# Hybrid decoder layer on 8 cores: two weight quarters split earlier, four weight chunks together in one tile, and two gate products placed apart

## The chip, the cores and the metric

One Trainium2 chip, all 8 cores. Each core runs the same program on its own 64 of the 512 rows, and reads all the weights from its own HBM. No core waits for another. The metric is device microseconds of the slowest core.

## The reference

A decoder layer with width 2048 over 512 tokens, all float32. After an RMSNorm, one projection gives q, k, v for 8 attention heads and x, g for 8 recurrent heads. Only the parts that matter here:

```
proj = hn @ w_in                     # q, k, v, x, g: 1024 columns each
xc = causal_depthwise_conv(x, ...)   # 4 taps along the tokens
r, i = sigmoid(xc @ w_rgate), sigmoid(xc @ w_igate)    # per head, 128 x 128
h = scan(a(r), b(r, i, xc))          # along all tokens
y_lru = h * gelu(g)
y_attn = stick_breaking_attention(q, k, v)
m = concat(norm(y_attn), norm(y_lru)) @ w_out
out = x + ... swiglu_ffn(norm(x + norm(m)))
```

The recurrence needs x for all tokens, so every core computes x whole (8 tiles of 128 channels by 512 tokens). q and g are needed only for the core's own rows. The attention's scores are computed through q times w_k ("wide" in the code), and the values through weighted x, so k and v are never formed.

## The kernel before

**Order of transfers.** Nearly all of the 207 MB comes in chunks of 1 MB, [128, 2048] float32. SyncE (SP) issues them in one fixed order, `plan`, made by the calls of `use` at lines 76 to 119. A chunk goes to the slot that comes free first by the due times given there: 13 slots of `ring`, later also `late`, `wide` and two others. Before each issue SP waits for the semaphore that says that the slot's last holder was used (line 396 onwards). The due times choose slots only; what waits in the program are semaphores, and SP waits in line, so a chunk that waits holds back all behind it. In the x stage the plan is: w_x and x chunks in turn, q 0 and 1, gates, then w_x 4 to 7, q 2 to 7, g 0 to 7, k 0 to 7, out 9 to 15, two chunks of x rows, v 0, and so on. A w_x chunk is free when all four of its quarters have low parts (`wx_split`), a q, g or out chunk when TensorE has used it (`chunk_used`). Out 9, 10, 11 and 12 take the slots of g 4, 5, 6 and 7. Out 13 and 14 take those of k 0 and 1, and out 15 that of the gate weights, free when the last head's gate products are done. Out 2 takes the slot of out 9.

**x tiles.** A float32 product that is to be exact and fast is made from three products of fp32r parts (lines 436 to 438): high by high, high by low, low by high. ScalarE makes the high part of a quarter of w_x (`wx_part`, line 792 is its copy) and of a row block of x (`xT_part`), VectorE the low part (`wx_rest`, line 1049, and `xT_rest`, line 1059). There are four buffers for quarters of w_x, taken in turn (`wx_turn`); `wx_part` waits until TensorE has done the quarter tile that used the buffer before (`x_quarter`). Tiles 0 to 3 are done in four turns: first row blocks 0 to 3 of every tile, from w_x chunk 0 and x chunk 0, then blocks 4 to 7, from chunks 1, and so on. Quarter h = 4n + q is that of tile n in turn q. Tiles 4 to 7 are done one after another, each in two halves of 8 row blocks with 24 products (`later_tile`), and between the halves of some stand other products.

**Rows of q and g.** `own_rows` (line 498) multiplies the core's own 64 rows by a chunk: 8 records of matmul a chunk, accumulated in bank 6.

**Recurrent heads.** For head n: VectorE takes x tile n and makes `conv(n)` (lines 1069 to 1075), which gives `xc_ready`. TensorE makes two products with the gate weights (`gates(n)`, line 485) in banks 4 and 5. ScalarE makes the sigmoids (`gate_values`), decays and a root, VectorE the rest in `recur_in` and `recur_on`. There is a buffer of each kind for two heads.

**After tile 7.** TensorE makes `queries_wide(0)` (line 522): four units in banks 0, 1, 2 and 7 from k 0 and 1. ScalarE copies units 0 and 2 into `wide`, VectorE units 1 and 3 (`wide_rest`, line 1210). `turn_wide(kt)` (line 537) transposes four blocks into bank 3 or 6, ScalarE makes the high part (`wq_part`), VectorE the low part (`wq_rest`), and `scores(kt)` uses both. `turn_wide(1)` writes bank 6, which held g, so `g_scaled` is waited for. After `scores(0)` comes `queries_wide(1)`, whose first unit takes bank 4 and so waits for the last head's sigmoids (`ri_ready`). After 16 steps of scores come the softplus, `suffix`, and the products with out 9 to 15 (`rows_out`, line 602), then the weighted sums, the v and out products and the FFN, which is most of the bytes.

Of the kernel before, what the change touches and what calls it, by code (L numbers as in the profile page):

```python
# [15 lines left out]
ALU = mybir.AluOpType  # L16
# [5 lines left out]
HEADS = 8  # L22
# [22 lines left out]
def decoder_layer(nc, xT, x_rows, x_own, valid, col_gains, row_gains, lru_params, gate_w, w_x, w_q, w_k, w_g,  # L45
# [26 lines left out]
    def use(kind, numbers, start, each):  # L72
        for m, n in enumerate(numbers):
            plan.append((kind, n))
            due[kind, n] = start + each * (m + 1)
# [11 lines left out]
    use("q", [6, 7], 98, 1.8)  # L87
    use("wx", [7], 115, 1)
    use("g", range(4), 116.7, 1.7)
    use("g", range(4, 6), 131, 1.8)  # L90
    use("g", range(6, 8), 140.2, 1.8)
    use("k", range(2), 143.6, 1.9)
    use("k", range(2, 4), 153.5, 1.9)
    Z_START, U_START = 160, 223
# [23 lines left out]
    with ctx:  # L118
# [7 lines left out]
        bank = [z_ps[:, n, :] for n in range(3)]  # L126
# [14 lines left out]
        rstd_own = rstd_in[:, 4:5]  # L141
# [8 lines left out]
        g_sb = q_sb  # L150
# [95 lines left out]
        xc_ready = sem("xc_ready")  # L246
# [94 lines left out]
        for key in plan:  # L341
            kind, n = key
# [24 lines left out]
        def until_used(engine, *key):  # L367

            engine.wait_ge(*freed[key])
# [62 lines left out]
        def _(pe):  # L432
# [39 lines left out]
            def row_scales():  # L472
# [2 lines left out]
                pe.matmul(bank[7], ones_minus, diag[:, :, :].rearrange("p t n -> p (t n)"), start=True, stop=True)\  # L475
                    .then_inc(across_ready, 1)

            def gates(n):
                pe.wait_ge(xc_ready, n + 1)
                if n == 0:  # L480
                    await_chunk(pe, "gates", 0)
                else:
                    pe.wait_ge(ri_ready, 2 * n)
                for g in range(2):
                    mm = pe.matmul(bank[4 + g], gates_sb[:, n, g, :], xc[n % 2][:, :], start=True, stop=True)  # L485
                mm.then_inc(gates_ready, 1)

            def own_rows(kind, ps, chunks):


                for n in chunks:
                    await_chunk(pe, kind, n)
                    w = chunk(kind, n)
                    for k in range(2):
                        kt = 2 * n + k
                        for hp in range(2):
                            at = k * HALF_W + hp * NC
                            mm = pe.matmul(ps[hp * OWN:(hp + 1) * OWN, :], own[:, kt, :], w[:, at:at + NC],  # L498
                                           start=kt == 0, stop=kt == KT - 1)
                    mm.then_inc(chunk_used, 1)  # L500
# [26 lines left out]
            def turn_wide(kt):  # L527
                dc, k = divmod(kt, 4)
                if k == 0:

                    pe.wait_ge(wide_out_a, 2 * (dc + 1))
                    pe.wait_ge(wide_out_d, 2 * (dc + 1))
                if kt >= 2:
                    pe.wait_ge(wq_split, kt - 1)
                ps = bank[3 + kt % 2 * 3]
                for hh in range(HH):
                    mm = pe.transpose(ps[:, hh * P:(hh + 1) * P], wide[:, dc % 2, hh, k * P:(k + 1) * P],
                                      ident[:, :])
                mm.then_inc(wide_turned, 1)
# [109 lines left out]

            def between_halves():  # L650
                gates(6)
                own_rows("g", bank[6], range(4, 6))

            later_tile(7, between_halves)
            own_rows("g", bank[6], range(6, 8))

            pe.wait_ge(x_out, HEADS - 1)
            pe.wait_ge(qT_ready, 1)
            queries_wide(0)
            gates(7)  # L660
            pe.wait_ge(g_scaled, 1)
            turn_wide(0)
            for kt in range(KT):
                if kt + 1 < KT:
                    turn_wide(kt + 1)
                scores(kt)
                if kt == 0:
                    queries_wide(1)
                if kt == 5:
                    pe.wait_ge(gelu_ready, 1)  # L670
                    turn(bank[7], g_sb, HH, g_turned)
                if kt in (2, 6):
                    queries_wide(2 + kt // 4)
# [114 lines left out]
        def _(act):  # L788
# [5 lines left out]
            def wx_part(h):  # L794

                if h == 0:
                    act.wait_ge(first_quarter, 16)
                else:
                    await_chunk(act, "wx", h % 4 if h < 16 else h // 4)
                m = wx_turn[h]  # L800
                if m >= 4:
                    act.wait_ge(x_quarter, m - 3)
                copy_high(wx_hi[:, wx_turn[h] % 4, :], wx_quarter(h), wx_high)

            def xT_part(q):
                if q:
                    await_chunk(act, "xT", q)
                for k in range(4):
                    kt = 4 * q + k
                    if kt == 0:  # L810
                        act.wait_ge(first_half, 16)
                    elif kt == 2:
                        await_chunk(act, "xT", 0)
                    copy_high(act_hi[:, kt, :], chunk("xT", q)[:, k * SEQ:(k + 1) * SEQ], xT_high,
                              scale=in_gain[:, kt:kt + 1])
# [6 lines left out]
            def gate_values(n):  # L822
                u = n % 2
                act.wait_ge(gates_ready, n + 1)
                if n >= 2:
                    act.wait_ge(lru_done, n - 1)
                for g, t in enumerate((r_t, i_t)):
                    nc.scalar.activation(t[u][:, :], bank[4 + g], ACT.Sigmoid, bias=prm[:, n, 5 + g:6 + g])\
                        .then_inc(ri_ready, 1)
# [16 lines left out]
            xT_part(0)  # L846
            for n in range(1, 4):
                wx_part(4 * n)
            xT_part(1)
            for n in range(3):  # L850
                wx_part(4 * n + 1)
            squares(0)
            wx_part(13)
            xT_part(2)
# [71 lines left out]
            def wq_part(kt):  # L926
                act.wait_ge(wide_turned, kt + 1)
                if kt >= 2:
                    act.wait_ge(z_step, kt - 1)
                copy_high(by_head(wq_hi[:, kt % 2, :]), by_row(bank[3 + kt % 2 * 3]), wq_high)  # L930

            act.wait_ge(lru_done, HEADS - 1)
            wq_part(0)
            wq_part(1)
            gate_values(HEADS - 1)
            wide_part(1)
            wq_part(2)
            for which in range(3):
# [105 lines left out]
        def _(dve):  # L1044
# [6 lines left out]
            def wx_rest(h):  # L1051
                dve.wait_ge(wx_high, wx_turn[h] + 1)
                rest(wx_lo[:, wx_turn[h] % 4, :], wx_quarter(h), wx_hi[:, wx_turn[h] % 4, :], wx_split)

            def xT_rest(q):
                for k in range(4):
                    kt = 4 * q + k
                    dve.wait_ge(xT_high, kt + 1)
                    nc.vector.scalar_tensor_tensor(out=act_lo[:, kt, :],  # L1059
                                                   in0=chunk("xT", q)[:, k * SEQ:(k + 1) * SEQ],  # L1060
                                                   scalar=in_gain[:, kt:kt + 1],
                                                   in1=act_hi[:, kt, :].bitcast(F32),
                                                   op0=ALU.mult, op1=SUB).then_inc(xT_split, 1)
# [19 lines left out]
            def recur(n):  # L1083
                recur_in(n)
                recur_on(n)

            def recur_in(n):

                u = n % 2
                dve.wait_ge(decay_ready, 3 * n + 3)  # L1090
                nc.vector.scalar_tensor_tensor(out=v_t[u][:, :], in0=v_t[u][:, :], scalar=1.0, in1=t_t[u][:, :],
                                               op0=ALU.add, op1=ALU.mult).then_inc(v2_ready, 1)
                step(nc.vector.tensor_tensor(i_t[u][:, :], i_t[u][:, :], xc[u][:, :], ALU.mult))

                step(nc.vector.tensor_tensor(i_t[u][:, 0:CORES], i_t[u][:, 0:CORES], valid_sb[:, :], ALU.mult))

            def recur_on(n):
                u = n % 2
                dve.wait_ge(mult_ready, n + 1)
                step(nc.vector.tensor_tensor(i_t[u][:, :], i_t[u][:, :], v_t[u][:, :], ALU.mult))  # L1100
                step(nc.vector.tensor_tensor_scan(t_t[u][:, :], a_t[u][:, :], i_t[u][:, :], 0.0,
                                                  ALU.mult, ALU.add))
                nc.vector.tensor_copy(h_own[:, n, :], t_t[u][:, CORES - 1::CORES]).then_inc(lru_done, 1)
# [3 lines left out]
            xT_rest(0)  # L1107
            for n in range(1, 4):
                wx_rest(4 * n)
            xT_rest(1)  # L1110
            for n in range(3):
                wx_rest(4 * n + 1)

            def add_squares(q):
                dve.wait_ge(squared, q + 1)
# [81 lines left out]
                wx_rest(h)  # L1197
            conv(6)
            recur(5)
            recur_in(6)  # L1200
            conv(7)
            recur_on(6)

            def wide_rest(dc):
                if dc >= 2:
# [3 lines left out]
                    dve.wait_ge(wide_made, unit + 1)  # L1209
                    nc.vector.tensor_copy(wide[:, dc % 2, hh, :], unit_bank(unit)).then_inc(wide_out_d, 1)  # L1210

            until_used(dve, "g", 7)
            nc.vector.tensor_scalar(g_sb[:, :], bank[6], rstd_own, None, ALU.mult).then_inc(g_scaled, 1)
            wide_rest(0)

            def by_head(t):
# [296 lines left out]
```

## Time and profile before

| | |
|---|---|
| time, median of 3 | 651.7 us (650.92 to 652.08) |
| profiled execution | 650.84 us; span of its slowest core (core 5) 649.1 us |
| spans of cores 0 to 7 | 648.9, 647.2, 648.9, 648.9, 648.0, 649.1, 648.5, 647.1 us |
| TensorE busy | 538.1 us (83%) |
| VectorE, ScalarE busy | 170.8 us, 169.0 us (26% each) |
| transfers | 208.12 MB, 321 GB/s over the span |

The span runs from the first to the last instruction of a core; the time of an execution is a little longer (1.7 us here). A share of DMA is the mean busy share of a core's 16 DMA engines in a stretch. "Us to landing" of an issue is the time from the start of its issue on SP's queue to its semaphore; it contains all that was queued before it. In the x stage TensorE, VectorE and ScalarE are busy at once, in the FFN TensorE waits for chunks.

### The profile page before, as it was taken

What the parts mean: (1) busy time and instruction counts of PE and PEld (TensorE: products, weight loads), DVE (VectorE), ACT (ScalarE), POOL (GpSimd) and SP (SyncE); (2) the same over time, 40 slices, a digit from 0 to 9 for tenths busy, and PEclk for the clock granted to TensorE, in tenths of its full rate; (3) what the DMA queues carried; (4) which work ended last, traced back from release to release, by engine and by line L of the source; (5) the groups of instructions that cost most, each with busy time, mean ns of one, the idle gap of its engine ahead of it and who ended that gap; (6) DMA issues with size and microseconds to landing.
All of it is one profiled execution on the core that took longest, in us unless ns stands there. A gap on an engine that the chain in (4) does not pass through costs nothing.

```text
span 649.1 us, 6315 instructions; the slowest of 8 cores (647.1 to 649.1 us)
## 1 busy us (share of the span) xinstructions
PE 538.1 (83%) x2660; PEld 266.0 (41%) x2660; DVE 170.8 (26%) x289; ACT 169.0 (26%) x248; POOL 2.6 (0%) x13
## 2 busy tenths in 40 slices
PE   4899999999999999999999986666657665666665
PEld 3777666545786688633333321211112111111111
DVE  3797688533534722013100000000000000000001
ACT  3772988545526633302000000000000000000001
POOL 1000000000000000000000000000000000000000
PEclk9999999999999999999999999999999999999999
DMA  8999986789999999999999999999999999999994
GB/s 247 338 343 335 345 273 194 206 280 297 338 338 345 325 338 332 327 341 340 338 336 343 334 341 338 340 340 339 338 342 339 339 336 345 340 339 341 335 344 155
DMA packets 29725, 208.12 MB, mean 321 GB/s; under 512 B 3696, under 2 KB 3712, under 8 KB 4864
## 3 DMA queue, kind: packets, MB, share of 16 engines
q1 hardware_dynamic: 29264, 207.65, 95.5%
q8 instruction: 21, 0.34, 0.2%
q10 hardware_dynamic: 432, 0.06, 0.1%
q14 instruction: 8, 0.07, 0.0%
HBM read 207.17 MB, written 0.52 MB: 320 GB/s over the span
## 4 chain that ended last, share of the span: by engine, by line
PE 48%; DMA 45%; ACT 3%; DVE 2%; SPq 0%; issue 0%; DVEq 0%; ACTq 0%
DMA late<-w_in_ffn 22%; DMA ring<-w_in_ffn 15%; PE z_ps L707 8%; DMA ring<-w_down 5%; PE bank L602 5%; PE bank L498 4%; PE z_ps L436 4%; PE z_ps L438 4%; PE z_ps L437 4%; PE bank L436 3%; PE bank L438 3%; DMA ring<-xT 3%; PE bank L591 3%; PE bank L437 3%; PE bank L485 2%; PE bank L522 1%
## 5 line engine op out<-in xcount | busy, mean ns | idle before, releaser
L707 PE MATMUL z_ps<-ring,own 128*64 128x512 f32 x352 | 82.9, 600 | 28.9 <-DMA ring<-w_in_ffn 28.9
L707 PE MATMUL z_ps<-late,own 128*64 128x512 f32 x256 | 60.8, 601 | 19.9 <-DMA late<-w_in_ffn 19.9
L602 PE MATMUL bank<-ring,h_sb 128*64 128x512 f32 x216 | 51.4, 601 | 22.7 <-DMA ring<-w_down 22.7
L707 PEld LDWEIGHTS z_ps<-ring,own 128*64 128x64 f32 x352 | 22.9, 136 | 83.3 <-DMA ring<-w_in_ffn 43.4
L436 PE MATMUL z_ps<-act,wx_hi 128*128 128x512 f32 x96 | 40.4, 420 | 10.3 <-DVE act L1059 8.3
L1027 ACT ACTIVATE silu_sb<-z_ps 128x256 f32<-128x256 f32 x6 | 2.3, 384 | 172.5 <-PE z_ps L505 172.5
L1027 ACT ACTIVATE silu_sb<-bank 128x256 f32<-128x256 f32 x5 | 1.9, 384 | 153.1 <-PE bank L505 153.1
L707 PEld LDWEIGHTS z_ps<-late,own 128*64 128x64 f32 x256 | 16.7, 136 | 59.2 <-issue 31.1
L602 PEld LDWEIGHTS bank<-ring,h_sb 128*64 128x64 f32 x216 | 14.1, 136 | 59.4 <-DMA ring<-w_down 31.9
L437 PE MATMUL z_ps<-act,wx_hi 128*128 128x512 f32 x96 | 38.4, 400 | 0.0
L438 PE MATMUL z_ps<-act,wx_lo 128*128 128x512 f32 x96 | 38.2, 398 | 0.0
L1395 DVE TENSOR_SCALAR q_sb<-z_ps,stat 128x512 f32<-128x512 f32 x10 | 7.5, 751 | 95.7 <-PE z_ps L707 95.7
L1403 DVE TENSOR_TENSOR h_sb<-z_ps,silu_sb 128x256 f32<-128x256 f32 x6 | 2.5, 424 | 108.1 <-ACT silu_sb L1027 108.1
L1403 DVE TENSOR_TENSOR h_sb<-bank,silu_sb 128x256 f32<-128x256 f32 x5 | 2.1, 425 | 104.4 <-ACT silu_sb L1027 104.4
L498 PE MATMUL bank<-ring,own 128*64 128x512 f32 x128 | 29.0, 598 | 0.0
L602 PE MATMUL bank<-late,h_sb 128*64 128x512 f32 x88 | 21.2, 600 | 9.4 <-DMA late<-w_down 8.5
L436 PEld LDWEIGHTS z_ps<-act,wx_hi 128*128 128x128 f32 x96 | 18.6, 194 | 16.2 <-issue 10.1
L792 ACT ACTIVATE wx_hi<-ring 128x512 fp32r<-128x512 f32 x32 | 19.2, 622 | 18.4 <-PE z_ps L438 13.1
L602 PE MATMUL bank<-ring,yT 128*64 128x512 f32 x104 | 23.1, 594 | 0.0
L436 PE MATMUL z_ps<-wq_hi,act 128*128 128x512 f32 (+1 forms) x64 | 21.9, 343 | 1.0 <-DVE wq_lo L1049 1.0
L1049 DVE TENSOR_TENSOR wx_lo<-ring,wx_hi 128x512 fp32r<-128x512 f32 x32 | 20.8, 687 | 7.1 <-ACT wx_hi L792 7.0
L436 PE MATMUL bank<-soft_hi,act 128*128 128x512 f32 (+1 forms) x64 | 22.4, 350 | 0.2 <-DVE soft_lo L1305 0.2
(231 smaller groups left out, 756.9 us busy)
## 6 DMA issues: line engine op xcount, KB each, us to landing
ring<-w_in_ffn SPq DMA_DIRECT2D x45, 1024.0 KB, 32.8
late<-w_in_ffn SPq DMA_DIRECT2D x32, 1024.0 KB, 32.5
ring<-w_down SPq DMA_DIRECT2D x27, 1024.0 KB, 33.5
ring<-w_out_rows SPq DMA_DIRECT2D x13, 1024.0 KB, 10.7
late<-w_down SPq DMA_DIRECT2D x11, 1024.0 KB, 33.4
ring<-w_q SPq DMA_DIRECT2D x8, 1024.0 KB, 27.9
ring<-w_g SPq DMA_DIRECT2D x8, 1024.0 KB, 16.0
ring<-w_k SPq DMA_DIRECT2D x8, 1024.0 KB, 9.1
```

What stands on the lines that cost most here:

```text
L436: pe.matmul(ps, lh, rh, start=start, stop=False, skip_group_check=shared)
L437: pe.matmul(ps, lh, rl, start=False, stop=False, skip_group_check=shared)
L438: return pe.matmul(ps, ll, rh, start=False, stop=stop, skip_group_check=shared)
L485: mm = pe.matmul(bank[4 + g], gates_sb[:, n, g, :], xc[n % 2][:, :], start=True, stop=True)
L498: mm = pe.matmul(ps[hp * OWN:(hp + 1) * OWN, :], own[:, kt, :], w[:, at:at + NC], start=kt == 0, stop=kt == KT - 1)
L522: mm = pe.matmul(unit_bank(unit)[hp * OWN:(hp + 1) * OWN, :], qT[:, hh, hp * OWN:(hp + 1) * OWN], chunk("k", n)[:, at:at + NC], start=True ...
L591: mm = pe.matmul(bank[7][hp * OWN:(hp + 1) * OWN, hh * P:(hh + 1) * P], uT[kt % 3][:, row:row + OWN], chunk("v", n)[:, at:at + P], start=k ...
L602: mm = pe.matmul(banks[c // 2][hp * OWN:(hp + 1) * OWN, :], lhs, chunk(kind, n)[:, c * NC:(c + 1) * NC], start=first, stop=last)
L707: mm = pe.matmul(ps[hp * OWN:(hp + 1) * OWN, :], lhs[:, kt, :], chunk("gu", 8 * i + n)[:, at:at + NC], start=first and kt == 0, stop=last ...
L792: nc.scalar.activation(dst, src, ACT.Copy, **scale).then_inc(done, 1)
L1049: nc.vector.tensor_tensor(dst, src, high_part.bitcast(F32), SUB).then_inc(done, 1)
L1395: nc.vector.tensor_scalar(gu_sb[:, :], bank[i % 2], rstd_ffn, None, ALU.mult).then_inc(gu_out, 1)
```

## The change

Three edits, and what follows from them on the engines' own orders:

1. ScalarE and VectorE split quarters 1 and 5 of w_x (second turn, tiles 0 and 1) before x chunk 1, and quarter 9 behind it. Before, all three came behind it.
2. The last head's gate products stand one before and one behind `turn_wide(0)`. ScalarE makes that head's sigmoids behind `wq_part(0)`, before `wq_part(1)`, not behind both.
3. g 6 and g 7 are used between the halves of x tile 7, behind g 4 and g 5, not behind the tile; the due times say so. VectorE scales g and ends head 6's recurrence ahead of `conv(7)`.

```diff
-    use("g", range(4, 6), 131, 1.8)
-    use("g", range(6, 8), 140.2, 1.8)
+    use("g", range(4, 8), 131, 1.8)
...
+            def gate(n, g):
+                return pe.matmul(bank[4 + g], gates_sb[:, n, g, :], xc[n % 2][:, :], start=True, stop=True)
...
-                for g in range(2):
-                    mm = pe.matmul(bank[4 + g], gates_sb[:, n, g, :], xc[n % 2][:, :], start=True, stop=True)
-                mm.then_inc(gates_ready, 1)
+                gate(n, 0)
+                gate(n, 1).then_inc(gates_ready, 1)
...
             def between_halves():
                 gates(6)
-                own_rows("g", bank[6], range(4, 6))
+                own_rows("g", bank[6], range(4, 8))
 
             later_tile(7, between_halves)
-            own_rows("g", bank[6], range(6, 8))
 
             pe.wait_ge(x_out, HEADS - 1)
             pe.wait_ge(qT_ready, 1)
             queries_wide(0)
-            gates(7)
+            pe.wait_ge(xc_ready, HEADS)
+            pe.wait_ge(ri_ready, 2 * HEADS - 2)
+            gate(HEADS - 1, 0)
             pe.wait_ge(g_scaled, 1)
             turn_wide(0)
+            gate(HEADS - 1, 1).then_inc(gates_ready, 1)
...
             for n in range(1, 4):
                 wx_part(4 * n)
+            wx_part(1)
+            wx_part(5)
             xT_part(1)
-            for n in range(3):
-                wx_part(4 * n + 1)
+            wx_part(9)
             squares(0)
...
             wq_part(0)
+            gate_values(HEADS - 1)
             wq_part(1)
-            gate_values(HEADS - 1)
             wide_part(1)
...
+            wx_rest(1)
+            wx_rest(5)
             xT_rest(1)
-            for n in range(3):
-                wx_rest(4 * n + 1)
+            wx_rest(9)
...
             conv(6)
             recur(5)
-            recur_in(6)
+            recur(6)
+            until_used(dve, "g", 7)
+            nc.vector.tensor_scalar(g_sb[:, :], bank[6], rstd_own, None, ALU.mult).then_inc(g_scaled, 1)
             conv(7)
-            recur_on(6)
...
-            until_used(dve, "g", 7)
-            nc.vector.tensor_scalar(g_sb[:, :], bank[6], rstd_own, None, ALU.mult).then_inc(g_scaled, 1)
             wide_rest(0)
```

## Rows read from the trace of the kernel before

**Rows 1.** The page: DMA rate in 40 slices of 16.2 us, core 5

```profile
GB/s 247 338 343 335 345 273 194 206 280 297 338 338 345 325 338 332 327 341 340 338 336 343 334 341 338 340 340 339 338 342 339 339 336 345 340 339 341 335 344 155
```

**Rows 2.** Stretches, core 5: length, busy PE, PEld, DVE, ACT, POOL, PEclk, DMA share, GB/s

```profile
120.00:130.00 10.00, 10.00 (x47) 5.94 (x44) 3.83 (x7) 5.13 (x6) 0.00 (x0) 1.00 1.01 285
140.00:150.00 10.00, 10.00 (x43) 3.76 (x42) 7.44 (x11) 1.19 (x2) 0.00 (x0) 1.00 0.83 247
150.00:160.00 10.00, 8.74 (x48) 5.32 (x47) 3.30 (x5) 6.08 (x10) 0.00 (x0) 1.00 0.99 290
160.00:220.00 60.00, 59.95 (x350) 41.71 (x349) 28.47 (x49) 31.69 (x48) 0.00 (x0) 1.00 1.00 336
```

**Rows 3.** Waits of SP's queue, core 5, 80 to 165: total, times, longest

```profile
SPq L418 <- PE bank L498: 51.7, 12, 12.7
```

**Rows 4.** Timeline, core 5, 18 to 24: start, duration, instruction, idle before

```profile
19.52 2.56 ACT L792 ACTIVATE act<-ring,gains 128x512 fp32r<-128x512 f32 x4 [6.18 <-DMA ring<-xT]
...
22.93 1.89 DVE L1049 TENSOR_TENSOR wx_lo<-ring,wx_hi 128x512 fp32r<-128x512 f32 x3
...
23.77 0.47 PE L436 MATMUL z_ps<-act,wx_hi 128*128 128x512 f32 x1 [2.01 <-DVE wx_lo L1049]
```

**Rows 5.** Waits of TensorE, core 0, 9 to 165

```profile
PE z_ps L436 <- DVE wx_lo L1049: 0.3, 1, 0.3
```

**Rows 6.** Waits of TensorE, core 3, 9 to 165 (the longest)

```profile
PE z_ps L436 <- DVE act L1059: 9.4, 1, 9.4
```

**Rows 7.** Timeline, TensorE, core 5, 131 to 155

```profile
131.72 3.65 PE L498 MATMUL bank<-ring,own 128*64 128x512 f32 x16
135.31 0.50 PE L436 MATMUL bank<-act,wx_hi 128*128 128x512 f32 x1
...
140.97 3.65 PE L498 MATMUL bank<-ring,own 128*64 128x512 f32 x16
144.46 2.74 PE L522 MATMUL z_ps<-ring,yT 128*64 128x512 f32 x12
...
147.99 1.98 PE L485 MATMUL bank<-xc,ring 128*128 128x512 f32 x4
149.81 1.04 PE L537 MATMUL bank<-ident,wide 128*128 128x128 f32 x8
151.88 0.50 PE L436 MATMUL z_ps<-wq_hi,act 128*128 128x512 f32 x1 [1.03 <-DVE wq_lo L1049]
...
154.32 3.80 PE L522 MATMUL bank<-ring,yT 128*64 128x512 f32 x16 [0.22 <-ACT i_t L828]
```

**Rows 8.** Timeline, VectorE, core 5, 140 to 152

```profile
141.15 0.69 DVE L1069 TENSOR_TENSOR xs<-bank,row_scale 128x512 f32<-128x512 f32 x1 [2.77 <-PE bank L438]
...
142.46 2.33 DVE L1075 SCALAR_TENSOR_TENSOR xc<-xs,prm,xc 128x512 f32<-128x512 f32 x3
...
148.11 0.69 DVE L1210 COPY wide<-bank 128x512 f32<-128x512 f32 x1
```

**Rows 9.** Timeline, ScalarE, core 5, 145 to 156

```profile
150.51 1.09 ACT L792 ACTIVATE wq_hi<-bank 128x512 fp32r<-128x512 f32 x2 [2.66 <-PE bank L537]
```

**Rows 10.** Issues and landing, core 5, 142 to 143.5: count, size, us to landing

```profile
ring<-w_out_rows SPq DMA_DIRECT2D x1, 1024.0 KB, 6.1
```

**Rows 11.** Issues, 204.5 to 206.2 (out 2): core 5, then core 3

```profile
ring<-w_out_rows SPq DMA_DIRECT2D x1, 1024.0 KB, 7.4
...
ring<-w_out_rows SPq DMA_DIRECT2D x1, 1024.0 KB, 5.8
```

**Rows 12.** Stretches, core 3, columns as in rows 2

```profile
207.00:208.00 1.00, 1.00 (x6) 0.29 (x4) 0.97 (x4) 0.32 (x1) 0.00 (x0) 1.00 0.68 238
208.00:209.00 1.00, 1.00 (x8) 0.33 (x6) 0.97 (x1) 0.63 (x1) 0.00 (x0) 1.00 0.99 385
```

**Rows 13.** Spans and granted clock of cores 3 and 5

```profile
core 3: 648.9 us, clock 0.949
...
core 5: 649.1 us, clock 0.997
```

## The prediction

> **What bounds the kernel now.** I read the page's slices first, then the stretches of the x stage, then what SP's queue and TensorE wait for, last the same views on the other cores.
>
> In the slices the transfers run at 320 to 345 GB/s nearly everywhere; the hole is in slices 6 to 10 [rows 1]. By stretches, core 5 moves 336 GB/s from 160 to 220, at a share of 1.00; from 140 to 150 the share is 0.83 [rows 2]. After 160 the share stays near 1.00 to the end, so the time is the bytes over some 338 GB/s plus whatever was not transferred before 160. An edit is worth the transfer time that it wins in the hole, if it keeps it later.
>
> Why is the queue short there? SP waits in line for a chunk's last reader: 51.7 us for the products of q and g (L498) [rows 3]. TensorE is busy in the stretches up to 150 (10.00 of 10) [rows 2]: it is TensorE's order of work that hands out slots. So two things count: when TensorE reaches a point, and in which order it frees chunks.
>
> **Part 1, the quarters of w_x.** On core 5 TensorE stops before 23.77. ScalarE waited for x's second chunk until 19.52, made its four high parts, and only then the quarters, whose low parts VectorE starts at 22.93 [rows 4]. Both quarters wait for buffers that x tiles 0 and 1 give back, and for w_x chunk 1, issued ahead of that x chunk; so ScalarE can do them in its idle 6.18 us. The first quarter is then ready before TensorE needs it, and x's high parts at 0.64 us apiece (2.56 / 4), each with VectorE's low part 0.7 us behind it, stay ahead of TensorE, which spends about 0.7 us on a row block (half a tile, 8 blocks, takes 5.66 us [rows 7]). The stall of 2.0 us goes on core 5. Late next: the third quarter (buffer free, made right behind x's chunk) and, from the same durations, the quarters of the third turn, some 0.5 us ahead of TensorE. Nothing of it should bite.
>
> But the time is that of the slowest core. The same view on core 0 shows a stall of 0.3 us [rows 5], and on core 3 none: it started late instead, after 9.4 us, so it reached the point later and the quarters were in time [rows 6]. Of eight such answers five have the stall (2.0, 1.9, 1.4, 1.2, 0.3) and three (cores 3, 4, 6) none. On those, the part is worth nothing; ScalarE now waits there for x tile 1 before x's second chunk, at worst one copy of 0.6 us late, hidden by some 2 us in which TensorE still works on the first quarter. So part 1: 2.0 us on core 5, 0.3 on core 0, 0 on core 3.
>
> **Part 3, g's chunks 4 to 7.** Two chunks take 3.6 us (131.72 to 135.31), half of x tile 7 takes 5.66 (135.31 to 140.97) [rows 7]. After the change g 6 and g 7 follow g 5: g 6 is released at about 137.1 and g 7 at 138.9, not at 142.8 and 144.5. The planner's order and slots stay as they are (I followed its costs through: no key gets another slot), so only the two issues behind these releases move, out 11 and out 12, by 5.6 us. Out 13 and 14 hang on queries_wide(0), which starts at 144.46 as before. The transfer issued at 142.95 met an empty queue and took 6.1 us to land [rows 10]; now it stands behind others. What is won in transfer time: at least the idle share, (1 - 0.83) x 10 = 1.7 us. At most also the low rate behind the hole: 247 and 290 GB/s over 10 us each are 5.37 MB, against 6.72 MB at 336, so 1.35 MB or 4.0 us [rows 2]. I take 3 us, between the two; both ends stay in the range.
>
> TensorE does the same work, so this part moves none of its later starts; but tile 7 ends 3.5 us later, at 144.45.
>
> **Part 2, the last head.** conv(7) took from 141.15 to 144.79 (142.46 + 2.33) [rows 8], beginning 0.2 us after TensorE had left the tile; now 144.65 to 148.3. Its cover is queries_wide(0), 144.46 to 147.99: TensorE waits about 0.35 us for gate product one, with everything of TensorE queued behind. VectorE copies units 1 and 3 of wide after it, done at 149.55, not at 148.80 (148.11 + 0.69). TensorE reaches the first turn at 149.3 and starts it at 149.6; before, it came behind both gate products, at 149.8. Then the second gate product (0.9) runs while ScalarE makes the high part, 0.6 us behind the turn. ScalarE's copy starts at 150.3, not at 150.51 [rows 9], and scores(0) at 151.7, not 151.88 [rows 7]: the wait of 1.03 us turns into work. At 154.32 TensorE had waited 0.2 us for the last sigmoids, which ScalarE made behind two copies (1.09) and now behind one; they are ready at 153.6, and queries_wide(1) starts at 153.9. TensorE is 0.4 us earlier from there on every core. If conv(7) ran 0.5 us longer, this 0.4 would be gone: 0 to 0.5 us for part 2. Out 15 waits for the last gate product and is issued 1.1 us later; with out 11 to 14 ahead of it in the queue that costs nothing.
>
> **Does the lead survive?** Up to 205 the issues behind 160 have others ahead of them; the first tight place is out 2, issued when TensorE has used out 9: 7.4 us to landing on core 5 and 5.8 on core 3, of eight between 5.8 and 7.5 [rows 11]. On core 3 the queue is running dry there already (share 0.68 from 207 to 208) [rows 12]. So 5.8 us is about a transfer that stands behind nothing, and slack is what is over it: 1.6 us on core 5, 0 on core 3, 0.2 to 1.7 on the rest. From here a core keeps only part 1 + the smaller of (lead) and (0.4 + slack):
> core 5: 2.0 + 2.0 = 4.0 (649.1 to 645.1); core 3: 0.4 (648.9 to 648.5); core 0 (slack 0.8): 0.3 + 1.2 = 1.5 (648.9 to 647.4); cores 4 and 6 1.4 and 2.0, to 646.6.
> The slowest would be core 3 at 648.5, 0.6 us below 649.1 [rows 13]; if its lack of slack is this execution's luck, the next is 647.4, 1.7 us below. I take 1.0 us. The profiled execution took 650.84, 0.9 below the median of 651.7; from the median I get 650.7.
>
> The Trainium skill (DMA: Bandwidth & Descriptors, "Anatomy of one DMA") gives a transfer about 2.0 us fixed plus bytes over 436 GB/s, which is 4.4 us for one of these. By that estimate core 3 would have 1.4 us of slack and the gain would be 2 us or more. The trace disagrees: 6.1 us for the one into an empty queue, and the dry spell on core 3 at 5.8. I stay with the rows.
>
> **Rivals.**
> (B) The lead is kept whole, because an unqueued landing needs less than 5.8 us, or core 3's place is filled by a core with slack. For: six of the eight landings leave slack of 1 us or nearly. Against: the share of 0.68 on core 3 [rows 12], and that one slow core is enough. Then 3.0 us: 648.7 (648.0 to 649.5).
> (C) Slower: the hole moves from 142 to 206 and a restart is paid there. Behind an empty stretch the rate is 285 GB/s for 10 us and more (120 to 130, 150 to 160), though the share is near 1; 10 us at 285 for 336 is 1.5 us, 20 us are 3.0 [rows 2]. Core 3 would lose 1.5 to 3.0 and win 0.4: 1.1 to 2.6 us slower, in the middle 653.5. It decides once the lead exceeds the slack by enough to empty the whole queue at 206 on the slowest core. Against it: core 3's small gap at 207 is followed by 385 GB/s [rows 12], with five more issues close behind.
> (D) It does not reach the time at all: parts 1 to 3 work, but the slowest core is one without stall or slack, and its end goes by its own transfer rate. 651.7, within 0.5.
>
> **Chances.** Forecast (gain 0.3 to 1.9, 649.8 to 651.4) 0.42; B 0.24; C 0.16; D 0.18. 0.2% is 1.3 us, about what a measurement here can tell from none. Faster by more: B and two fifths of the forecast, 0.40. Slower by more: nearly all of C, 0.14. Within: the rest, 0.46. Range 648.4 to 652.9: it leaves out a third of B (below 648.4) and over half of C.
>
> **What would show it.** Right: no wait of TensorE at 21 to 24 us on cores 5, 2, 7, 1, while first and second quarter start together on 3, 4, 6; out 11 issued near 137; share near 1.0 and over 310 GB/s from 140 to 160; scores(0) 0.2 us and queries_wide(1) 0.4 us earlier against tile 7's start; out 2 landing in about 5.8 us on every core, with a dip in the share at 206 to 210. Wrong: out 2 with 7 us and more (the lead was small or the slack larger), rates under 300 from 208 to 218 (C), or a wait of over 1 us before the last head's gate product.

## The result, and the profile after

The changed kernel takes 650.2 us in the median against 652.1 us of the kernel before in the same series: ratio 0.9969, 95% interval 0.9959 to 0.9980. By the ratio that is 2.0 us faster (1.3 to 2.7). The profiled execution took 649.1 us, with spans of 644.6 to 647.4 us; core 7 is the slowest of them.

The page's slices after, answering to [rows 1]:

```profile
GB/s 253 340 342 339 343 270 194 234 305 332 332 339 323 309 341 341 333 338 341 337 341 343 341 331 339 341 342 342 340 339 336 341 337 343 342 344 337 338 334 124
```

Slices 8 and 9 (113 to 146 us) went from 206 and 280 to 234 and 305. Slices 13 and 14 fell to 323 and 309: there is a new dent at about 200 to 225 us. The stretches of core 5 in the kernel before, then in the kernel after (columns as in rows 2) show both:

```profile
140.00:160.00 20.00, 18.74 (x89) 9.07 (x88) 10.74 (x16) 7.27 (x12) 0.00 (x0) 1.00 0.91 268
200.00:206.00 6.00, 6.00 (x34) 3.16 (x34) 2.15 (x4) 4.23 (x9) 0.00 (x0) 1.00 0.99 348
206.00:220.00 14.00, 14.00 (x72) 6.56 (x69) 9.96 (x19) 10.09 (x16) 0.00 (x0) 1.00 0.99 326
```

```profile
140.00:160.00 20.00, 19.52 (x95) 11.22 (x94) 8.54 (x13) 9.21 (x14) 0.00 (x0) 1.00 1.00 320
200.00:206.00 6.00, 6.00 (x30) 2.06 (x30) 2.64 (x5) 5.80 (x9) 0.00 (x0) 1.00 0.63 227
206.00:220.00 14.00, 13.82 (x72) 7.30 (x69) 11.18 (x23) 9.40 (x17) 0.00 (x0) 1.00 0.99 315
```

From 140 to 160 the share goes from 0.91 to 1.00 and the rate from 268 to 320 GB/s: the hole is filled. From 200 to 206 the share falls from 0.99 to 0.63: the queue is dry before out 2 is issued, on this core at 203.76.

TensorE after, on core 7, from queries_wide(0) to queries_wide(1), answering to [rows 7] (start, duration, instruction, idle before):

```profile
142.70 2.80 PE L523 MATMUL z_ps<-ring,yT 128*64 128x512 f32 x12
145.32 1.03 PE L523 MATMUL bank<-ring,yT 128*64 128x512 f32 x4
146.50 1.13 PE L478 MATMUL bank<-xc,ring 128*128 128x512 f32 x2
147.79 0.63 PE L538 MATMUL bank<-ident,wide 128*128 128x128 f32 x4 [0.16 <-DVE wide L1216]
148.26 1.02 PE L478 MATMUL bank<-xc,ring 128*128 128x512 f32 x2
149.12 0.60 PE L538 MATMUL bank<-ident,wide 128*128 128x128 f32 x4
...
149.89 0.50 PE L435 MATMUL z_ps<-wq_hi,act 128*128 128x512 f32 x1 [0.17 <-DVE wq_lo L1053]
...
152.03 3.81 PE L523 MATMUL bank<-ring,yT 128*64 128x512 f32 x16
```

One gate product (L478) stands on each side of the first turn (L538). From queries_wide(0) to scores(0) it is 7.19 us against 7.42 before (core 5, rows 7), and to queries_wide(1) 9.33 against 9.86. The wait of 1.03 us is now 0.17.

### The profile page after: what moved, and what is told of

It reads as the page before. It is cut to its first block, busy times and chain, and to the rows that moved or that the text cites. A ratio compares the mean times of both kernels' runs of the same rounds, so it can differ in the third digit from the quotient of the medians.

```text
span 647.4 us, 6315 instructions; the slowest of 8 cores (644.6 to 647.4 us)
## 1 busy us (share of the span) xinstructions
PE 560.7 (87%) x2660; PEld 272.5 (42%) x2660; DVE 171.2 (26%) x289; ACT 168.9 (26%) x248; POOL 2.6 (0%) x13
## 4 chain that ended last, share of the span: by engine, by line
PE 61%; DMA 33%; DVE 2%; ACT 2%; SPq 0%; issue 0%; DVEq 0%; ACTq 0%
DMA ring<-w_in_ffn 15%; PE z_ps L710 15%; DMA late<-w_in_ffn 11%; PE bank L603 8%; DMA ring<-w_down 5%; PE z_ps L435 5%; PE z_ps L437 5%; PE z_ps L436 5%; PE bank L499 4%; PE bank L435 3%; PE bank L437 3%; PE bank L436 3%; PE bank L592 3%; PE bank L478 2%; PE bank L523 2%; DMA ring<-w_x 2%
## 5 line engine op out<-in xcount | busy, mean ns | idle before, releaser
L710 PE MATMUL z_ps<-ring,own 128*64 128x512 f32 x352 | 91.2, 653 | 24.3 <-DMA ring<-w_in_ffn 24.3
L710 PE MATMUL z_ps<-late,own 128*64 128x512 f32 x256 | 67.6, 662 | 15.1 <-DMA late<-w_in_ffn 15.1
L603 PE MATMUL bank<-ring,h_sb 128*64 128x512 f32 x216 | 54.8, 638 | 17.0 <-DMA ring<-w_down 17.0
L710 PEld LDWEIGHTS z_ps<-ring,own 128*64 128x64 f32 x352 | 24.9, 146 | 83.9 <-issue 47.9
L710 PEld LDWEIGHTS z_ps<-late,own 128*64 128x64 f32 x256 | 18.5, 148 | 58.1 <-issue 37.2
L603 PEld LDWEIGHTS bank<-ring,h_sb 128*64 128x64 f32 x216 | 15.3, 144 | 55.2 <-issue 31.6
L603 PE MATMUL bank<-late,h_sb 128*64 128x512 f32 x88 | 22.6, 637 | 7.0 <-DMA late<-w_down 6.1
L603 PE MATMUL bank<-ring,yT 128*64 128x512 f32 x104 | 25.1, 637 | 0.0
```

What stands on the lines that cost most here:

```text
L603: mm = pe.matmul(banks[c // 2][hp * OWN:(hp + 1) * OWN, :], lhs, chunk(kind, n)[:, c * NC:(c + 1) * NC], start=first, stop=last)
L710: mm = pe.matmul(ps[hp * OWN:(hp + 1) * OWN, :], lhs[:, kt, :], chunk("gu", 8 * i + n)[:, at:at + NC], start=first and kt == 0, stop=last ...
```

## A ledger of bytes, and TensorE's arrival

All runs are read by two figures. They put most of the times in order, not all: part 2 alone fits neither. The first is when out 2 is issued, which is when TensorE is done with out 9, in the mean of the eight cores of the profiled execution. The second is what has been moved by a given time: the rates of the stretches 0-96, 96-140, 140-160, 160-200, 200-206, 206-220, each a mean over the cores, times their lengths, summed.

| kernel | out 2 issued | its landing | MB by 160 | MB by 220 | GB/s 206-220 | us against before (95%; minus is faster) |
|---|---|---|---|---|---|---|
| before | 205.38 | 6.9 us | 45.85 | 65.99 | 317 | |
| whole change | 203.56 | 6.6 | 47.16 | 66.58 | 303 | -2.0 (-2.7 to -1.3) |
| part 1 alone | 204.09 | 6.5 | 46.37 | 66.57 | 326 | -1.2 (-1.9 to -0.7) |
| part 2 alone | 203.81 | 8.1 | 46.05 | 66.48 | 338 | -0.4 (-1.2 to +0.4) |
| part 3 alone | 205.16 | 5.4 | 46.88 | 66.21 | 295 | +0.1 (-0.6 to +0.7) |
| parts 1 and 2 | 203.05 | 7.8 | 46.35 | 66.81 | 337 | -1.5 (-2.1 to -0.8) |
| parts 2 and 3 | 204.76 | 5.8 | 46.80 | 66.32 | 300 | -0.7 (-1.2 to -0.1) |
| parts 1, 2, half of 3 | 202.81 | 6.7 | 46.82 | 66.89 | 316 | -2.1 (-3.0 to -1.2) |

The last column is the ratio of a kernel's runs to those of the kernel before on the same chip, times 650 us. The other columns of a row are from one profiled execution, and the rows come from several chips; among the four kernels with the old order of quarters, the start of the first q product alone differs by 0.45 us in the mean of the cores (44.90 to 45.35). The whole change has 1.31 MB more by 160, which is 3.9 us at 338 GB/s. By 220 it has 0.59 MB more, 1.7 us. Of its lead 1.22 MB is left by 200 and 0.79 by 206: nearly all of the rest is lost between 200 and 220.

The bound behind it: the plan has 59 chunks ahead of out 2, 61.9 MB at 1.049 MB each. With 0.2 MB of small transfers on other queues that makes 62.1 in the ledger. Until TensorE is done with out 9, no core can have moved more, however early it was. The kernel before had moved 61.3 MB in the mean when it issued out 2 at 205.38 (59.47 by 200, then 346 GB/s). The 0.8 MB up to the bound are an estimate of its slack: 2.2 us.

## Experiments

### One part at a time

Part 1 alone: only the diff's lines on wx_part and wx_rest.

```diff
+            wx_part(1)
+            wx_part(5)
             xT_part(1)
-            for n in range(3):
-                wx_part(4 * n + 1)
+            wx_part(9)
```

> Only the w_x quarters 1 and 5 move ahead of x's second chunk. Theory A (the time follows TensorE's arrival at out 2, because the queue runs dry there whatever was won before): TensorE comes to the q products of the first turn 1.2 us earlier in the mean of the cores and no core is left at the old time, out 2 is issued 1.2 us earlier, the hole at 142 us stays (share 0.83 from 140 to 150), and the time falls by 1.0 to 1.5 us. Theory B (the predicted one: cores without a stall gain nothing and one of them is the slowest): 0 to 0.4 us. Theory C (what counts is the filled hole at 142): 0 to 0.4 us too.

Measured: ratio 0.9981 (0.9971 to 0.9990), 1.2 us. Out 2 is issued 1.3 us earlier, while the hole at 142 is still there (core 5):

```profile
140.00:160.00 20.00, 18.73 (x94) 9.61 (x91) 10.59 (x16) 8.62 (x13) 0.00 (x0) 1.00 0.87 278
```

So B, my prediction for this part, falls (its 0 to 0.4 us lie outside the interval of 0.7 to 1.9), and the filled hole isn't needed for the gain. A's other claim, that no core is left at the old time, was too strong: core 0 issued out 2 at 205.03. Its products came at the faster rate only from 15.4 us, the latest of the eight.

Part 2 alone: the gate products around the first turn, `gate_values(7)` behind `wq_part(0)`.

```diff
+            gate(HEADS - 1, 0)
             pe.wait_ge(g_scaled, 1)
             turn_wide(0)
+            gate(HEADS - 1, 1).then_inc(gates_ready, 1)
```

> Only the last head's gate products stand around the first turn. The waits of 1.0 and 0.2 us of TensorE at 151 and 154 us go down to 0.2 and 0; queries_wide(1) starts 0.7 to 1.0 us earlier against queries_wide(0), as conv(7) is not late here. Theory A: out 2 is issued that much earlier and the time falls by 0.5 to 1.0 us. Theory C: 0.

Measured: 0.9994 (0.9982 to 1.0006). TensorE needs 1.1 us less from queries_wide(0) to out 2, more than the top of what was expected. The time does not follow by as much. The queue was not dry here (a share of 0.97 to 1.02 from 200 to 206), so one reading is that what the core has moved by 206 is set by the earlier hole, and arriving early adds only what can still be used. The ledger does not bear this out: by 220 this kernel has 0.49 MB more than the one before, 1.4 us, and the time shows 0.4. The interval reaches from a gain of 1.2 us to a loss of 0.4, so A isn't confirmed by this run and C isn't refuted. Why so little of it arrives stays open.

Part 3 alone: g 4 to 7 between the halves of tile 7, with VectorE's order and the due times.

```diff
-                own_rows("g", bank[6], range(4, 6))
+                own_rows("g", bank[6], range(4, 8))
```

> Only g's chunks 4 to 7 together between the halves of x tile 7. The hole at 142 is filled: share 0.97 or more from 140 to 150, over 300 GB/s. TensorE waits 0.4 us more for conv(7), so out 2 is issued at the old time or 0.3 us later. Theory A: the queue is dry between 203 and 207 on every core and what was won is lost again: time within 0.6 us of before. Theory C: 2 to 3 us faster.

Measured: 1.0001 (0.9991 to 1.0011). This is the clearest of the runs. Core 5:

```profile
140.00:160.00 20.00, 18.58 (x88) 10.58 (x87) 9.50 (x15) 7.33 (x12) 0.00 (x0) 1.00 0.98 313
200.00:206.00 6.00, 6.00 (x33) 3.16 (x34) 2.15 (x4) 4.22 (x9) 0.00 (x0) 1.00 0.92 328
206.00:220.00 14.00, 14.00 (x72) 6.56 (x69) 9.96 (x19) 10.10 (x16) 0.00 (x0) 1.00 0.87 279
```

By 160 it is 1.03 MB, 3.0 us, ahead of the kernel before, exactly what I took for the lead. By 220 only 0.22 MB is left, and the time shows none of it. Two things take the lead. The dry stretch, at 204 to 208 on this core, leaves 0.53 MB of it by 206 in the mean: the cores have then moved 62.08 MB, which is the bound, where the kernel before has 61.55. Then comes the rate behind it: 295 GB/s from 206 to 220 in the mean of the cores, against 317 in the kernel before, which is another 0.31 MB. Part of these 14 us is still dry on some cores (a share of 0.85 to 0.99). From 210 to 220 the shares are 0.97 and more and the rate is 307, against 313 in the kernel before and 336 in parts 1 and 2.

### Leaving one part out

Parts 1 and 2, without part 3, run in two series:

> The change without its third part: g 6 and 7 behind tile 7 as before. Theory A: out 2 is issued 1.9 to 2.2 us earlier than before, as in the whole change, and the time falls by 1.7 to 2.2 us, although the hole at 142 is there. Theory C: at least 1.2 us of the whole change's 2.0 are missing, so 0.8 us or less.

> The change without its third part. Theory A2: 1.5 to 2.2 us faster than before, equal to after_again within 0.5 us or better; out 2 issued 2.2 us earlier than before and landing 7 to 9 us later, so with slack; 337 GB/s from 206 to 220. Theory C: 0.8 us or more slower than after_again.

and beside the second of them the whole change once more:

> The whole change once more, beside the change without its third part on one chip. Theory A2 (a core can have moved 59 chunks at most when TensorE is done with out 9; a lead beyond that is lost, and the restart behind the dry stretch runs at some 300 GB/s for 14 us instead of 337): 1.5 to 2.0 us faster than before, and not faster than p12_again; dry at 203 to 206 (share 0.8), 300 GB/s from 206 to 220. Theory C (the filled hole counts): at least 0.8 us faster than p12_again.

Measured: 0.9977 (0.9967 to 0.9987) in the first. In the second 0.9968 (0.9957 to 0.9979), beside the whole change at 0.9978 (0.9967 to 0.9989). The intervals overlap, so the two can't be told apart; that part 3 brings 0.8 us or more to the other two, as C needs, is not what they show. Core 5 without part 3 is not dry at 200 and runs at full rate behind it:

```profile
200.00:206.00 6.00, 6.00 (x30) 2.01 (x28) 2.79 (x8) 5.34 (x8) 0.00 (x0) 1.00 0.98 344
206.00:220.00 14.00, 13.82 (x72) 7.78 (x69) 11.21 (x23) 10.02 (x17) 0.00 (x0) 1.00 0.99 339
```

Without part 1:

> The change without its first part. Theory A2: TensorE comes to out 2 0.5 us earlier than before (the arrangement around the first turn), the lead of the filled hole is lost at 203 to 206 and the restart is paid: 0 to 0.7 us faster than before, 1.2 us slower than the whole change. Theory B (predicted: part 1 is worth nothing to the slowest core): as the whole change, 2.0 us faster.

Measured: 0.9990 (0.9981 to 0.9999), 0.7 us. Out 2 comes 0.6 us before the old time. The other 1.3 us of the whole change (2.0 against 0.7; a difference of two series) are part 1's.

### The whole change with TensorE delayed ahead of out 8

```diff
+                if n == HEADS:
+                    await_chunk(pe, "out", n)
+                    for c in range(8):
+                        pe.matmul(bank[5][...], yT[:, n, :], chunk("out", n)[...], start=True, stop=True)
                 rows_out("out", yT[:, n, :], n, bank[5:7], n == HEADS, n == 2 * HEADS - 1)
```

> The whole change, with eight needless products of out 8's chunk ahead of the first out product (their results are overwritten): 3.6 us more of TensorE just before out 9 is used. Theory A and A2: out 2 is issued 3.6 us later and the time rises by 3.4 to 4.0 us against after_again, though TensorE is idle for tens of us in the FFN. If the time were bytes over rate with slack at that place, it would rise by less than 1.5 us.

Measured: 667.1 us beside 663.2 of the whole change on the same chip: 3.9 us more for 3.6 us of products, and slower than the kernel before (1.0031, 1.0020 to 1.0043). In the medians all of the delay reaches the end. The two profiled executions show less of it: out 2 is issued at 219.1 against 216.5 in the mean of the cores, 2.6 us later where 3.6 was expected. TensorE's granted clock was not the same in them (0.85 against 0.81 on core 5 from 24 to 80). Core 5, the whole change and then with the delay, shows what it is paid with, a queue that is dry for a third of the stretch:

```profile
206.00:220.00 14.00, 14.00 (x81) 9.54 (x81) 4.64 (x8) 8.63 (x14) 0.00 (x0) 0.98 0.89 306
206.00:220.00 14.00, 14.00 (x74) 8.15 (x74) 6.03 (x11) 9.18 (x14) 0.00 (x0) 0.95 0.64 226
```

The chip of this series gave a second test that nobody had planned. All kernels took some 13 us longer there (the whole change 663.2 against 650.2). Core 5 of the whole change, first on this chip, then on that of the first series:

```profile
24.00:80.00 56.00, 56.00 (x207) 39.28 (x206) 38.85 (x68) 31.68 (x43) 0.00 (x0) 0.81 1.00 342
```

```profile
24.00:80.00 56.00, 56.00 (x241) 40.18 (x240) 45.73 (x78) 38.63 (x52) 0.00 (x0) 1.00 1.00 339
```

TensorE was busy without a break in both. Its granted clock was 0.81 of full speed in the mean of the stretch, between its two levels of 1.2 and 2.4 GHz, against 1.00, and it did 207 records of products instead of 241. Transfers ran alike (342 and 339 GB/s). Out 2 was issued at 216.5 instead of 203.6 in the mean of the cores: 12.9 us later, and the median is 13.0 us longer. The agreement is closer than the evidence: the two profiled executions lie 15.3 us apart (664.4 and 649.1), and behind 220 the chips were not alike either (in the mean of the cores 329 GB/s from 256 to 316, where the faster chip, 13 us ahead, has 338 from 243 to 303). So most of the 13 us came by TensorE's arrival; that all did is not shown.

### One chunk left out, before and behind out 2

```diff
+                elif key == ("out", 15):
+                    sp.dma_start(slots[s][:, 0:64], src[:, 0:64]).then_inc(loaded[s], 16)
```

and the same with ("gu", 20).

> The whole change, with out 15 loaded to 64 of 2048 columns (the rest of its slot holds old data, so the output is not the reference's): 1.0 MB or 3.1 us less to transfer before out 2. Theory A2 (59 chunks at most until out 9 is used): the queue only runs dry earlier and longer before 206, and the time stays within 0.8 us of the whole change. If every byte counts: 3.1 us less, 5 us faster than before.

> The whole change, with gate and up chunk 20 of the FFN loaded to 64 of 2048 columns (output not the reference's): the same 1.0 MB less, but behind out 2. All theories: 3.1 us less than the whole change, 5 us faster than before.

Measured: with out 15 left out 0.9974 (0.9963 to 0.9984), 1.7 us faster than before; with the FFN's chunk left out 0.9930 (0.9918 to 0.9943), 4.6 us faster. These two ran in one series, on one chip: 649.1 and 646.4 us for the same number of bytes. The whole change without any omission has 2.0 and 1.5 us in its two series. So 1.0 MB less ahead of out 2 brings no gain that can be seen, and the same 1.0 MB behind it brings 2.6 to 3.1 us, about its 3.1 us of transfer. Core 5 with out 15 left out has its saving as idle time:

```profile
140.00:160.00 20.00, 19.52 (x96) 11.14 (x95) 9.05 (x15) 8.65 (x13) 0.00 (x0) 1.00 0.89 298
200.00:206.00 6.00, 6.00 (x33) 2.44 (x33) 2.15 (x4) 5.21 (x9) 0.00 (x0) 1.00 0.69 261
```

### Half of part 3

If the first lead that fits into the slack at out 2 is kept and only what is beyond it is lost, one chunk between the halves should do better than two.

```diff
-                own_rows("g", bank[6], range(4, 6))
+                own_rows("g", bank[6], range(4, 7))
...
-            own_rows("g", bank[6], range(6, 8))
+            own_rows("g", bank[6], [7])
...
-            recur_in(6)
+            recur(6)
             conv(7)
-            recur_on(6)
```

> The change with half of its third part: g 4, 5 and 6 between the halves of x tile 7, g 7 behind it. It fills part of the hole at 142, no more than the slack of some 2 us that the change without its third part has at out 2, and conv(7) is not late. Theory A2: the queue stays short of dry at 206 (out 2 lands in 6 to 7 us, over 320 GB/s from 206 to 220), and the time is 0.3 to 1.0 us below p12_again and after_again, some 2.5 us faster than before. Theory A (arrival at out 2 alone): as p12_again.

> The change with g 4 to 6 between the halves and g 7 behind tile 7, once more on another chip. Theory A2: 2.0 to 3.0 us faster than before; out 2 issued 2.2 us earlier than before and landing 6 to 7.5 us later; 320 GB/s or more from 206 to 220.

Measured: 0.9964 (0.9952 to 0.9977) and 0.9968 (0.9954 to 0.9981), 2.4 and 2.1 us faster than before. In the series with all three it is the fastest: 662.2 against 662.7 without part 3 and 663.2 with all of it. From queries_wide(0) to out 2 TensorE needs 60.2 us on core 5, 60.1 without part 3 and 60.7 in the whole change: conv(7) is in time. Out 2 is issued at 202.8, the earliest of all; against parts 1 and 2 (203.05) that is only an earlier start in this execution. On core 5 the queue is nearly full before it:

```profile
200.00:206.00 6.00, 6.00 (x32) 2.00 (x30) 2.79 (x7) 5.50 (x8) 0.00 (x0) 1.00 0.97 335
206.00:220.00 14.00, 13.84 (x73) 7.65 (x70) 11.22 (x23) 9.87 (x17) 0.00 (x0) 1.00 0.99 312
```

The rate behind it is 316 GB/s in the mean, a little below the 320 expected. The intervals of the three overlap, so that it beats the whole change is likely by its place in the one common series and its ledger, not shown. It does beat the kernel before.

## Why the prediction was right or wrong, point by point

The range (648.4 to 652.9) and the direction held; the gain was 2.0 us where 1.0 was forecast and 0.3 to 1.9 was its band. One step failed outright, and the rest of the sum was a little too high.

- **The bound, and what frees slots.** Held in the main: part 3 alone won 3.0 us of transfer and no time, part 1 alone 1.3 us of arrival and 1.2 of time. Part 2 alone is the exception, 1.6 us of arrival and 0.4 of time.
- **Part 1 on the cores with a stall.** Held: no core waits for a quarter of w_x between 21 and 24 us. Three still wait 0.4 to 0.8 us for one at about 14, in the first turn, as before.
- **Part 1 on the cores without one.** This is the step that failed: I took the missing stall of cores 3, 4 and 6 [rows 6] for a property of these cores, and one of them for the slowest. Core 3's first wait was 9.4 us in both kernels, so it did not start later than others. Its products followed each other in 0.43 us until 14.70 before and until 12.50 after, then in 0.23 us. Core 3 before, at this point and over the stretch around it:

```profile
14.27 0.63 PE L438 MATMUL z_ps<-act,wx_lo 128*128 128x512 f32 x1
14.70 0.49 PE L436 MATMUL z_ps<-act,wx_hi 128*128 128x512 f32 x1
15.03 0.40 PE L437 MATMUL z_ps<-act,wx_hi 128*128 128x512 f32 x1
...
12.00:16.00 4.00, 4.00 (x13) 3.12 (x13) 1.89 (x3) 1.23 (x3) 0.00 (x0) 1.00 0.98 322
```

Where in 11.1 to 16.0 us the pace changes differs from execution to execution and from core to core. A core where it is late has no stall or a short one, one where it is early waits for the quarter. With the same order of quarters as before, the run without part 1 has its longest stall on core 3 itself:

```profile
23.85 0.47 PE L435 MATMUL z_ps<-act,wx_hi 128*128 128x512 f32 x1 [1.97 <-DVE wx_lo L1052]
```

On a late core the part does bring little, as I wrote: with the slow pace until 15.3 or later, cores 4 and 6 before began the second turn at 23.6 and 23.7, and four such cores in kernels with the part at 23.0 to 23.4. But such a core need not be the last. In the four kernels with the old order (before, part 2, part 3, parts 2 and 3) the last core to begin the second turn was each time one that stalled (by 0.4 to 2.0 us), at 23.7 to 24.1; in the six with the new order there is no such stall, and the last began at 22.3 to 23.4. The first q products came 1.2 us earlier in the mean in this pair of executions (44.12 against 45.35), the last of the eight cores 1.3 us earlier (44.42 against 45.71). Over all ten it is 1.0 us for both (means of 44.1 against 45.1, last cores of 44.8 against 45.8), so some 0.2 us of the pair is luck. Alone the part brought 1.2 us where my sum had 0 for the slowest core.
- **The stalls as I read them.** My 1.9, 1.4 and 1.2 us on cores 2, 7 and 1 took in waits in the first turn, near 14 us, which the part doesn't touch. In the second turn they were 1.4 and 0.9 us, and none on core 1:

```profile
14.66 0.50 PE L436 MATMUL z_ps<-act,wx_hi 128*128 128x512 f32 x1 [1.17 <-DVE wx_lo L1049]
```

- **Part 3's times.** Held: on core 7 out 11 was issued at 137.14 and landed 12.2 us later behind others, and the lead of part 3 alone was 3.0 us.
- **Part 2 with conv(7) late.** Held to 0.2 us: scores(0) 0.23 us and queries_wide(1) 0.53 us earlier, for 0.2 and 0.4. TensorE waited at 146.5 for the first gate product. The price of that cover was higher than I put it. Without part 3, part 2 is worth 1.1 us of arrival, with it 0.5, so part 3 costs 0.6 us of arrival.
- **The lead lost at out 2.** Held on every core: shares of 0.76 to 0.96 from 200 to 210, against 0.98 to 1.01 before, and 0.63 on core 5 from 200 to 206.
- **The slack at out 2.** Mis-sized, since the time to landing does not measure it. I read 5.8 us as the landing behind an empty queue, and named 7 us and more as a sign that I was wrong. In the changed kernel the share fell on every core (the lowest single microsecond from 203 to 206 has 0.08 to 0.70), and out 2 still landed in 4.7 to 7.6 us, in 7.0 or more on four of the eight. The shortest is core 4's:

```profile
ring<-w_out_rows SPq DMA_DIRECT2D x1, 1024.0 KB, 4.7
```

Core 1 took 7.1 us, though its share was 0.29 from 204 to 206. By the bytes (the ledger) the kernel before had some 2.2 us of slack in the mean, an estimate, against 1.1 by my reading. The Trainium skill's estimate that the prediction set aside (DMA: Bandwidth & Descriptors, "Anatomy of one DMA"), 4.4 us, lies a little below the shortest of these. Its fit is for transfers issued by GpSimd, and these are SP's. I had said that the trace disagreed with it, which holds for most of the landings and hardly for the shortest.
- **Rival C, the restart.** My forecast left it out, and one of its signs came: from 208 to 218 five of the eight cores ran under 300 GB/s. But it cost less than C had. From 206 to 220 the kernels that ran dry had 295 to 303 GB/s. Against the 317 of the kernel before that is 0.2 to 0.3 MB, 0.6 to 0.9 us; against the 337 of parts 1 and 2 it is 0.5 to 0.6 MB, 1.4 to 1.7 us. Even without part 1 the change was 0.7 us faster than before, where C had 1.1 to 2.6 us slower.
- **The sum.** Part 1 brought 1.2 us alone and 1.3 within the whole, for 0; the other two parts together 0.7 for 1.0. So the forecast was half of the gain because of one term, and it held its range because the range was wide enough for that.

## What to carry to other kernels

Where transfers wait for slots, ask how many bytes can have been moved when a given use is over. That number is set by the order of slots and not by how early the queue was filled: a hole in the transfers upstream of such a point costs nothing as long as the queue catches up before it. Where the queue was dry there, a microsecond of the engine that frees the slots was worth about a microsecond at the end (3.9 us for 3.6), although it idles later (TensorE of core 5 is busy for 219 of the 300 us from 300 to 600). And a stall that some cores lack in one execution isn't a property of those cores: look for what they waited for instead.

## What the runs showed of the hardware

- Behind a dry queue the rate is low for ten microseconds and more although the engines' share is near 1: 301 to 307 GB/s from 210 to 220 in the mean of the cores, at shares of 0.97 to 1.01, against 336 and 338 in parts 1 and 2 and in part 2 alone. A dry queue is not the only thing that goes with it: the kernel before was not dry (a share of 0.99 from 200 to 208) and had 313. Why was not tried.
- The first products of an execution ran 0.43 us apart for 2.7 to 6.1 us, then 0.23, in the same program and with TensorE at work without a break. 512 columns in these times are 1.2 and 2.2 a nanosecond, near TensorE's two clock levels of 1.2 and 2.4 GHz, but the granted clock reads 1.00 in the rows of both. The spread among cores is larger than the stall that the first part removes.
- The same program took 650 us on one chip and 663 on another. TensorE's granted clock from 24 to 80 us was 1.00 on all cores of the first and 0.81 to 0.87 on those of the second, and 0.89 to 0.90 from 96 to 140. Transfers ran at the same rate from 24 to 80.
- A low clock cost nothing where TensorE waits for chunks. In the kernel before the clock was 0.81 from 300 to 400 on six cores and 1.00 on cores 4 and 5 (the 0.949 and 0.997 of rows 13), and all of them moved 338 to 341 GB/s there.
